# Token blocks of 128, 128, 256, 256 and 256 + 32 in a decoder layer whose experts are gathered behind the blocks

**Trace summary.** The page is one execution under the profiler, slowest core; times in us unless marked ns, Lnnn a source line. Parts: engine busy times, 40 slices in busy tenths (PEclk is TensorE's granted clock), DMA queues, the critical chain, the costliest instruction groups (busy, mean ns, idle before and its releaser), DMA issues. The chain is left out here.

```text
span 3880.2 us, 50602 instructions
## 1 busy us (share of the span) xinstructions
PE 2990.0 (77%) x17733; PEld 1925.6 (50%) x17733; DVE 2777.9 (72%) x5655; ACT 1424.1 (37%) x3840; POOL 1256.6 (32%) x1135
## 2 busy tenths in 40 slices
PE   6868578886888898859788898767687977766665
PEld 5846357564635564537336564444354654432221
DVE  2336886487769786887678886986587765886676
ACT  3213533224355353324463452233442443232232
POOL 0011222122344432323344433233345432434442
PEclk8889779898989998979789998888788789888888
DMA  4377658897999999979999999989899799989998
GB/s 159 129 295 299 242 202 300 300 362 298 408 362 378 382 416 413 414 305 388 369 367 389 410 417 410 389 318 397 339 349 406 309 385 401 414 326 419 422 422 344
DMA packets 243888, 1363.35 MB, mean 351 GB/s; under 512 B 31705, under 2 KB 51417, under 8 KB 107298
## 3 DMA queue, kind: packets, MB, share of 16 engines
q0 software_dynamic: 152064, 1107.36, 71.2%
q1 hardware_dynamic: 91570, 252.76, 17.5%
HBM read 1336.99 MB, written 24.05 MB: 351 GB/s over the span
## 5 line engine op out<-in xcount | busy, mean ns | idle before, releaser
L2044 POOL DMA_INDIRECT ring<-in_uv_dram,expert_id x1056 | 1219.4, 1155 | 2576.7 <-PE acc L2262 1206.7
L2146 DVE CUSTOM_DVE_ANT_0 ring<-ring,h_tile 128x1024 f32<-128x1024 f32 x1056 | 1279.3, 1227 | 455.5 <-DMA ring<-in_uv_dram,expert_id 417.2
L2262 PE MATMUL acc<-ring,diag 128*128 128x512 f32 (+1 forms) x2472 | 1311.1, 673 | 325.2 <-ACT diag L2227 249.0
L2262 PEld LDWEIGHTS acc<-ring,diag 128*128 128x128 f32 (+1 forms) x2472 | 488.9, 209 | 929.6 <-issue 497.4
L2069 DVE SCALAR_TENSOR_TENSOR y_dve<-ring,weights,y_dve 128x1024 f32<-128x1024 f32 x429 | 553.9, 1291 | 33.8 <-ACT weights L2215 26.6
L2209 ACT ACTIVATE acts<-dots 128x2 f32<-128x2 f32 x528 | 107.3, 203 | 1136.0 <-DVE dots L2146 1115.7
L796 PE MATMUL front<-hT,weights_in 128*128 128x257 f32 (+6 forms) x1600 | 315.0, 354 | 36.9 <-DVE hT L1547 28.8
L796 PEld LDWEIGHTS front<-hT,weights_in 128*128 128x128 f32 (+2 forms) x1600 | 269.4, 194 | 95.2 <-DVE hT L1547 32.0
L1146 PE MATMUL front<-h2T,weights_in 128*128 128x256 f32 (+2 forms) x1280 | 260.4, 361 | 15.1 <-DMA weights_in<-in_w_all_dram 13.7
L1146 PEld LDWEIGHTS front<-h2T,weights_in 128*128 128x128 f32 x1280 | 229.0, 207 | 67.9 <-issue 45.7
L2215 ACT ACTIVATE weights<-acts,gate 128x1 f32<-128x1 f32 x1056 | 254.1, 288 | 17.2
(11 more groups left out here) (330 smaller groups left out, 3444.3 us busy)
## 6 DMA issues: line engine op xcount, KB each, us to landing
weights_in<-in_w_all_dram SPq DMA_DIRECT2D x340, 512.0 KB, 8.1
ring<-in_uv_dram,expert_id POOLq DMA_INDIRECT x1056, 11.7
sub_keys<-in_sub_keys_dram SPq DMA_DIRECT2D x5, 1024.0 KB, 19.8
h_tile<-in_final_g_dram SPq DMA_DIRECT2D x9, 512.0 KB
x_rows<-in_x_dram SPq DMA_DIRECT2D x8, 512.0 KB, 13.3
x_rows<-x_rows SPq DMA_DIRECT2D x8, 512.0 KB, 8.1
h_rows<-h_rows SPq DMA_DIRECT2D x8, 512.0 KB, 8.4
h_tile<-h_rows SPq DMA_DIRECT2D x8, 512.0 KB, 8.9
```

Source lines behind the costliest of these rows:

```text
L2044: e.indirect_dma_start(out=self.ring[:, kk % RING, :], out_offset=None, in_=self.i["uv"], in_offset=bass.IndirectOffsetOnAxis(ap=self.idx[ ...
L2146: n = e.tensor_tensor_reduce(part, part, self.hrow[:, m % 2, :], 1.0, 0.0, ALU.mult, ALU.add, self.dot[:, z, k:k + 1])
L2262: z = e.matmul(self.acc[0:n, d, :], self.diag[:, (at - 1) % 4, 0:n], self.ring[:, kk % RING, D + d * 512:D + (d + 1) * 512], start=first, ...
```

**Old kernel.**

| | us |
|---|---|
| time, median of 3 runs | 3868.19 (3863.65 to 3879.59) |
| the profiled execution's own time | 3882.05 |
| its span | 3880.2 |
| TensorE busy | 2990.0 (77%) |
| VectorE busy | 2777.9 (72%) |
| ScalarE busy | 1424.1 (37%) |
| GpSimd busy | 1256.6 (32%) |

**Reference program.**

```python
def hybrid_layer(x, ...):
    proj = rms_norm(x, norm1_g) @ w_in + b_in              # 20 column pieces + 16 gate pieces
    att = window_attn(q, k, v, sinks)                      # window 128; samples also see a cache
    rw, wkv_t, shift_t = rwkv7_time_mix(...)               # recurrence over tokens, state carried on
    merged = gate_a * (att @ w_up_a) + gate_b * (rw @ w_up_b)
    x = x + merged @ w_o
    return x + peer_ffn(rms_norm(x, norm2_g), ...)

def peer_ffn(xt):                                          # per token and each of 8 heads
    q = (xt @ w_query).reshape(tokens, 8, 2, 128)
    s = einsum("thcd,hcnd->thcn", q, sub_keys)             # 2 x 128 key scores
    sv, si = top_k(s, 16)                                  # best 16 of each half
    best_s, best_pos = top_k(all 16 x 16 sums of sv, 16)
    idx = the 16 expert numbers;  gate = softmax(best_s)
    act = gelu(einsum("thkd,td->thk", expert_u[idx], xt))
    return einsum("thk,thkd->td", gate * act, expert_v[idx])
```

**Change tried.** The blocks hold 1, 1, 2, 2 and 2 tiles (the last with the 32 samples, 288 columns) instead of 1, 2, 2, 2 and 1. The slots at which the fronts of blocks 1 to 4 are reached become 36, 110, 238 and 366 (they were 48, 172, 298 and 430). The mix `GROWING`, which gave most weighted rows of the first slots to VectorE, holds only where the first block is smaller than the second, and so no longer applies. In the last block three pieces (two tiles and the samples) pass through the stages that had two: three buffers for the rows and the remaining keys, a wait before the third piece's use of a shared row buffer, and separate places for the samples' best keys. The output product of the third piece takes two more of the six front banks; the samples' scores are in banks 4 and 5 as before. The rest makes room on chip: the candidate sums share memory with `hot`, and the square's unused output goes to `h2T`.

```diff
-BLOCK_TILES = (1, 2, 2, 2, 1)
+BLOCK_TILES = (1, 1, 2, 2, 2)
-NX = max(max(BLOCK_TILES) * P, LT + TS)
+NMAX = max(BLOCK_TILES) * P
+NX = max(NMAX, LT + TS)
+NPIECE = max(BLOCK_TILES[-1] + 1, max(BLOCK_TILES))
-FETCHED = (0, 48, 172, 298, 430)
+FETCHED = (0, 36, 110, 238, 366)
+NTOP = TOPS + NU - TILES * PH
+def top_slot(u):
+    return u % TOPS if u < TILES * PH else TOPS + u - TILES * PH
-        self.cand = sb("cand", P, TOPK * TOPK)
-        self.cleft = sb("cand_left", P, TOPK * TOPK)[:]
+        self.cand, self.cleft = (self.hot[:, n, :, :].rearrange("p a b -> p (a b)") for n in range(2))
-            self.xr = s1("x_rows", P, 2, D)
+            self.xr = s1("x_rows", P, NPIECE, D)
+            self.junk = self.h2T[:].rearrange("p k n -> p (k n)")[:, 0:D]
-            self.kleft = s1("keys_left", P, 2, 2, NKEY)
+            self.kleft = s1("keys_left", P, NPIECE, 2, NKEY)
-                e.activation(self.h[0:n, tl % 2, :], self.xr[0:n, tl, :], ACT.Square, accum_out=self.qcol[0:n, tl, 0:1]
+                e.activation(self.junk[0:n], self.xr[0:n, tl, :], ACT.Square, accum_out=self.qcol[0:n, tl, 0:1]
+                if tl >= 2:
+                    e.wait_ge(self.q_turned, 2 * (m - 1))
+                    e.wait_ge(self.rows_out[tl - 2], 32 * stored_rows(tl - 2, q))
-                each = [(n % 2, u % TOPS, z, fb[:, bank + z, at:at + NKEY]) for n, (u, bank, at) in enumerate(units)
+                each = [(n, top_slot(u), z, fb[:, bank + z, at:at + NKEY]) for n, (u, bank, at) in enumerate(units)
-                    if u >= TOPS:
+                    if TOPS <= u < TILES * PH:
...
```

More of the change, by code:

```diff
@@ L60 @@
 NSLOT = NU * SLOTS
+ATT_END = (2 * G * 2 + 2 * G + 2 * G) * WIN + 5 * 2 * G + 8
+ROPE_END = ATT_END + 2 * P + 7 * NX + 2 * TS + NSHIFT * (1 + NB) + 8
 def last(q):
@@ L407, in buffers @@
         self.sinks = sb("sinks", P, NQ)
-        self.within = sb("within", P, NX + TS)
+        self.within = sb("within", P, NMAX + TS)
         self.par = sb("pair_par", P, NP4, 5)
@@ L430, in buffers @@
         self.fold = sb("fold", P, TS)
-        self.sv = sb("top_s", P, TOPS, 2, TOPK)
-        self.si = sb("top_i", P, TOPS, 2, TOPK, dt=U32)
+        self.sv = sb("top_s", P, NTOP, 2, TOPK)
+        self.si = sb("top_i", P, NTOP, 2, TOPK, dt=U32)
         self.sif = sb("top_if", P, 2, TOPK)
-        self.cand = sb("cand", P, TOPK * TOPK)
-        self.cleft = sb("cand_left", P, TOPK * TOPK)[:]
         self.bs = sb("best_s", P, TOPK)
@@ L474, in buffers @@
                         self.cs = s2("rope_cs", P, 2, NX)
-                        s2("space_0", P, 672)
+                        s2("space_0", P, ATT_END - (KT + 1 + 2) * (1 + NX) - NSHIFT * NB - 2 * NX)
                         self.krow = s2("k_rows", P, 2, P)
@@ L507, in buffers @@
                     s1("el_" + n, P, NP4 * NX) for n in ("dec", "a", "kk", "t0", "t1", "cum"))
-                s1("space_1", P, 1256)
                 self.w2a2 = s1("w2a2", LW + LA, NP4, P)
                 self.g2 = s1("g2", LG, NP4, P)
+                s1("space_1", P, max(2, ROPE_END + G * NX - 6 * NP4 * NX - 2 * NP4 * P))
                 self.lmask = s1("level_masks", P, LEVELS + 1, P)
@@ L519, in buffers @@
             self.r1, self.nsa, self.apt = (big("ch_" + n) for n in ("r1", "nsa", "apt"))
-            big("space_2")
+            s1("space_2", P, 2 * NP4 * NX - 3 * NP4 * P)
             self.araw = big("ch_araw")
@@ L550, in buffers @@
             s1 = lambda n, *s, dt=F32: self.sb(a, n, list(s), dt)
-            self.xr = s1("x_rows", P, 2, D)
+            self.xr = s1("x_rows", P, NPIECE, D)
             self.h = s1("h_rows", P, 2, D)
             self.g2row = s1("g2_row", P, D)
-            s1("space_3", P, 520)
+            s1("space_3", P, (2 * NP4 + 2 + G) * NX + KT * (1 + NX) - (NPIECE + 3) * D)
             self.qcol = s1("col2", P, 3, 2)
             self.h2T = s1("h2T", P, KT, NX)
+            self.junk = self.h2T[:].rearrange("p k n -> p (k n)")[:, 0:D]
             self.sk = s1("sub_keys", P, NHALF, NKEY)
             self.qTq = s1("queryT", P, 2, NX)
-            self.kleft = s1("keys_left", P, 2, 2, NKEY)
+            self.kleft = s1("keys_left", P, NPIECE, 2, NKEY)
     def fenced(self, e, q, phase, pos):
@@ L1530, in front_dve @@
         ch.settle()
-        for lo, hi, every in ((0, NX, CH), (NX, NX + TS, NS)):
+        for lo, hi, every in ((0, NMAX, CH), (NMAX, NMAX + TS, NS)):
             ch(e.memset(self.within[:, lo:hi].rearrange("p (c w) -> p c w", w=every)[:, :, 0], 0.0))
@@ L1672, in front_dve @@
             e.wait_ge(self.el_act, 8 * q + 4)
-            starts = self.within[:, NX - prompt(q):NX - prompt(q) + N]
+            starts = self.within[:, NMAX - prompt(q):NMAX - prompt(q) + N]
             for l in range(NP4):
@@ L2078, in pairs @@
             q, h = scored(u)
-            sv = self.sv[:, u % TOPS, :, :]
+            sv = self.sv[:, top_slot(u), :, :]
             ch.settle()
@@ L2082, in pairs @@
             e.sem_inc(self.passed, 1)
-            ch(e.tensor_tensor(self.cand[:].rearrange("p (a b) -> p a b", a=TOPK),
+            ch(e.tensor_tensor(self.cand.rearrange("p (a b) -> p a b", a=TOPK),
                                sv[:, 0, :].unsqueeze(2).to_broadcast([P, TOPK, TOPK]),
@@ L2089, in pairs @@
                 e.wait_ge(self.exp_by, u)
-            ch(e.max(out=self.bs[:, 0:8], in_=self.cand[:]))
+            ch(e.max(out=self.bs[:, 0:8], in_=self.cand))
             ch.settle()
-            ch(e.max_index(out=self.bp[:, 0:8], in_max=self.bs[:, 0:8], in_values=self.cand[:]))
-            ch(e.match_replace(out=self.cleft, in_to_replace=self.bs[:, 0:8], in_values=self.cand[:],
+            ch(e.max_index(out=self.bp[:, 0:8], in_max=self.bs[:, 0:8], in_values=self.cand))
+            ch(e.match_replace(out=self.cleft, in_to_replace=self.bs[:, 0:8], in_values=self.cand,
                                imm_value=-3.0e38))
@@ L2188, in ids_cast @@
                 e.wait_ge(self.idx_by, u)
-            e.copy(self.sif[:], self.si[:, u % TOPS, :, :]).then_inc(self.sif_by, 1)
+            e.copy(self.sif[:], self.si[:, top_slot(u), :, :]).then_inc(self.sif_by, 1)
         def exps(u):
```

**After the run.** Run time went up by 2.5%.

The changed kernel took 3968.06 us (median of 4 runs, 3957.91 to 3971.6) against 3865.92 us for the kernel before (4 runs): a ratio of 1.0253, 95% interval 1.0222 to 1.0284. It is 102 us slower.

What follows compares the result with a forecast made beforehand. Transfers were to set the pace where slots are plentiful, fronts elsewhere. Start 244, then blocks 325, 620, 800 and 1010, slots alone 825: 3824 us against 3850, about 25 less, so 3845 us, range 3770 to 3945.

Steps and rivals of the forecast that it cites:

- The starting point: Whole kernel: the loss lies in the start, about 244 us, and the second block, 256 front tokens against only 64 slots.
- the early gain: Second block, half as wide with 36 slots: TensorE near 285 us busy, so 325 us; before, that stretch took 556 us.
- The third block: Third block: 375 us of front and 74 slots, TensorE 550 us busy, so 620 us.
- The fourth: Fourth block: as the old third block, 800 us.
- The last block: Last block: another tile adds about 180 us, ten slots fewer take away 25; TensorE 870 us busy, so 1010 us.
- The slots alone: Slots behind the last block: 490 us as before and some 67 more slots at 5 us, 825 us.
- bound by TensorE: Last block: TensorE binds it; with the longer tail it nearly pays back the gain in the early blocks.
- The warning: Last block keeps the old TensorE density, 0.76, and takes 1140 us; kernel ends near 3970 us; chance of slower 0.34.

**Why the prediction was wrong.**

The prediction was 3845 us, about 25 us less than before: the narrow second block was to save time, and a wide last block and a longer row of slots at the end were to take nearly all of it back. The kernel took 3968.06 us, 102 us more than before.

**The cause of the 102 us.** With a last block of two tiles, only six tiles, 384 slots, can be ready before the last front has scored its first keys; before the change it was seven tiles, 448 slots. The list therefore puts that front at slot 366 instead of 430, and 64 slots that ran beside fronts run bare, with no front beside them, behind the last one. That alone, with the old blocks kept, took 3941.07 us against 3865.76: 75 us. The mechanism is in the last block's rows: with 134 slots beside a narrow last front the transfers idled 63 us of it, with 78 slots 137 us. The bare end does not earn it back, for it already ran with the transfers busy and can only take its 5 us a slot. The changed kernel shows the same sum in another place: its wide last front, with 135 slots for 288 tokens, idles 145 us, and over the span its transfers idle 480 us, against 484 us with only the 64 slots moved and 427 us before. That its own order pays the same price is argued from these idle times; there the 64 slots cannot be put back beside the last front, since they are not ready. The rest, some 27 us, goes with the order of the blocks and was not isolated; how a block's slots are dealt out over its stages (`SHARES`) was not varied either. Of about that size are the 33 us by which the same bytes kept the transfers busy longer (3453 to 3486 us), which the old order with slot 366 does not show (3449 us); why the packets took longer stays open.

**The starting point was half right.** The prediction said that the loss lies in the start and in the wide second block, where slots are few. The rows bear this out, 139 us of idle time in that block. But it took the saving for a gain of the whole kernel. The narrow second block idled 74 us, the third then 79 instead of 41, and the last 145 instead of 63. Slots beside fronts are a limited stock; the change spent 64 of them.

**The step that failed** is the size of the early gain. The prediction sized each block by TensorE's busy time over a density, the share of the block for which TensorE is busy. For the second block it took 285 us of TensorE at a density of 0.88, so 325 us to slot 36. TensorE's time was nearly right, but the density was 0.75, and the block took 396 us:

```profile
244.00:640.00 396.00, 297.19 (x2384) 226.25 (x2385) 234.77 (x558) 147.92 (x368) 83.17 (x78) 0.84 0.81 306
```

No row stood behind 0.88: the wide second block before the change had 0.75 too, 419 us of 556. Nor was the early gain one of the whole kernel. With the narrow block placed fourth, and the second and third blocks as before the change, the kernel took 3963.49 us, no more than with the narrow block second.

**The others.** The third block was forecast at 620 us and took 618, by luck: TensorE was busy 524 us of it and not 550, at a density of 0.85 and not 0.89. The fourth was put at the 800 us of the old third block, which ran 122 slots; it ran 129.5 at the same 6.5 us each and took 846. The last block was put at 1010 us and took 979 to slot 366. The slots alone were put at 825 us, 159 slots with 5 us for each added one; 161 slots at 5.4 us took 865. The errors are +71 for the second block, then -2, +46, -31 and +40, together the 124 us between the forecast 3580 us and the measured 3704 us of these stretches.

**Whether TensorE binds the last block stays open.** The prediction called it bound by TensorE. When 122 of the weighted rows beside the last front were given to VectorE, TensorE's busy time there fell from 844 to 687 us and the block took 1031 us instead of 1033. But VectorE's busy time rose from 725 to 873 us, and GpSimd, which issues the transfers, waited 368 us for VectorE's rows where it had waited 431 us for TensorE's. Either the one engine bound the block after the other, or neither did, and the transfers wait out the gaps that a step of the front opens in the one order that front and slots share on every engine. The Trainium skill, in "PSUM — Partial Sum Buffer", section "Engine vs sequencer instructions", says that the queues of ScalarE, VectorE and GpSimd are strictly first in, first out and that matmuls start in program order; these waits agree with it.

**The warning came near for the wrong reason.** The way to a slower kernel that was named, 3970 us by a last block of 1140 us, gives the measured time within 2 us, but the last block took 979 us on that count. The time came from the second block, the fourth and the bare end, each longer than forecast; that the totals meet is luck.

**What was not the cause.** With the two lists put back and all other edits kept, the kernel took 3869.53 us (1.0004 of before), so the shared memory and the moved outputs are free. The third piece's wait, which the old blocks do not have, held VectorE for 3.0 us of the changed kernel. With VectorE's early mix restored it took 3957.52 us, 10 us less than the changed kernel, with intervals that overlap. With the narrow block fourth and the early blocks as before it took 3963.49 us, so where the narrow block stands hardly matters. In the changed order, moving 26 more slots behind the last front left the time at 3964.58 us. So the price of a moved slot is not even: over the 64 slots between 430 and 366, in the old order, it was about 1.2 us each (75 over 64).

**What to carry to other kernels.**

When a bandwidth-bound stream hides behind a front, count the pieces of the stream that can exist before the last front's own are ready: here the size of the last block set that number, and the smaller last block hid more. Size a schedule by the idle time of the transfers, stretch by stretch, and see that the sum over all stretches falls; a stretch that improves by borrowing slots from its neighbours is no gain. Take the density of a new block from the nearest row of the old one. An engine busy eight tenths of a stretch need not be its bound, and moving its work away tests that only where the engine that takes the work has room: here VectorE went from 725 to 873 us of a block of 1031.

**What the runs showed of the hardware.**

Between 3300 and 3400 us of the changed kernel, with slots alone, the transfers ran like this:

```profile
3300.00:3400.00 100.00, 67.24 (x121) 25.77 (x121) 61.92 (x95) 24.36 (x95) 42.30 (x41) 0.88 1.01 421
```

421 GB/s, nearly all of it read from device memory, on one core. The Trainium skill, in "DMA: Bandwidth & Descriptors", section "Where 436 GB/s comes from", gives about 358 GB/s per core, a memory stack's rate divided by two cores, as the side that binds for such transfers, and 425 GB/s as measured for a large one; the trace, with one core running, is near the second and well above the first.

The same 152064 packets of the indirect transfers took 2763 us of the 16 engines before (71.2% of 3880.2), 2792 us in the changed kernel (70.4% of 3965.9) and 2757 us with the old blocks and the last front at slot 366 (70.1% of 3933.0). With the old lists put back it was 2754 us (71.2% of 3867.5), so differences of some 10 us mean nothing; the changed kernel's is larger. Bytes alone do not fix the transfers' time. It is longer in the stretches in which the transfers also idle more. In the trace, a packet of 8192 bytes of these transfers took 324 ns on average in the third block before (41 us idle) and 340 ns in that of the changed kernel (79 us idle), 326 and 338 ns in the last block (63 and 145 us idle), and 318 and 316 ns with slots alone. Why it is longer there stays open.

When weighted rows moved off TensorE in the last block, it was busy 687 us of the block instead of 844, and its mean granted clock there fell from 0.88 to 0.77, a mean of stretches at 2.4 GHz and at 1.2 GHz. The matmuls of the weighted rows that it kept took 759 ns each there instead of 670. The block's time did not change (1031 and 1033 us).
